# Even layer reordered around its loads and the sample's steps; final norm with features on partitions; last down projection in three parts

## Chip, cores and metric

The kernel runs on the 8 NeuronCores of one Trainium2 chip. Each core does the same program on its own prompt of 2048 tokens and on 16 of the 128 sample tokens; no core talks to another. The metric is the device time in microseconds (us) of the slowest core.

## What is computed

One inference step of a two-layer decoder trunk. D_MODEL is 1024, the feed-forward width 2816, 4 attention heads over 256 memory tokens. The reference, cut to what matters here:

```python
def _trunk(x, mem_k, mem_v, hist_a, hist_b, hist_d, pos0, W):
    for layer in range(2):
        h = _rmsnorm(x, W['norm_mix'][layer])
        if layer % 2 == 0:                         # the even layer
            p = h @ W['w_in_even'][i]              # 1024 -> 3 x 512
            za = p[..., :D_A] * sigmoid(p[..., D_A:2 * D_A])
            zb = p[..., 2 * D_A:]
            ca, ha = _causal_dwconv(za, hist_a[i], ...)       # 31 taps
            ya = silu(_layernorm(ca, ...))
            yb, hb = _multiscale_pool(zb, hist_b[i], ...)
            x = x + concatenate([ya, yb], axis=-1) @ W['w_out_even'][i]
        else:
            ...                                    # spatial gate and short conv
        x = x + _cross_attn(_rmsnorm(x, ...), mem_k[layer], mem_v[layer], ...)
        x = x + _swiglu(_rmsnorm(x, ...), w_gate, w_up, w_down)
    y = _rmsnorm(x, W['norm_final'])
```

It is run for the prompt (`mem_k`, `mem_v` computed from `mem_prompt` by `wk_x`, `wv_x`) and for the sample (keys and values from a cache, states of the convolutions from inputs). The outputs are y of both, the computed keys and values, and the new states.

## The kernel before

**Layout.** Features lie on partitions: the residual stream x of the prompt is four tiles `xT[0..3]` of 128 x 8 x 512 float32 (8 chunks of 128 features, 512 tokens each), that of the sample is `xS`, 128 x 8 x 16. Matmuls are bf16, 128x128 weights against 512 columns, 8 of them for one output chunk. They go to 8 PSUM banks `pb`, handed out in turn by `Table.bank`; whoever takes a bank waits until its last user's readers are done.

**Programs.** Each engine has one program, written out by hand: `pe_prog`, `act_prog`, `dve_prog`, `pool_prog` (loads that cast float32 to bf16, in POOL's DMA queue q0) and `sp_prog` (loads and stores without a cast, in SP's DMA queue q1). An engine runs its list strictly in order; `wait_ge` holds it until a semaphore of another has come far enough.

**Norms.** `act_sq` squares an x tile, `pe_rms` sums over features with a matrix of 1/1024 (8 matmuls), `act_rstd` takes Ln and Exp, and `dve_h` (L1700, 8 instructions) scales x into `hT`. A change between Ln/Exp, Sigmoid and Silu costs ScalarE a table load.

**Even layer**, per tile t of 512 tokens: `pe_in` (4 chunks c, for each an a, a g and a z group of 8 matmuls; weights `Win[c]`, loaded as win_e[c]); ScalarE's Sigmoid of g and copy of z; VectorE's `za`; the sliding sums `dve_pool`; SP copies `za` into the shifted layout `Z4`, in two halves of 16 DMAs of 67.5 KB (`sp_z4`, L457); `pe_pool` (4 matmuls) and `pe_conv` (128 matmuls, L790, which wait for their half of `Z4`); ScalarE's `act_conv`; LayerNorm (`pe_ln`, `act_ln`, `dve_lnvar`, `dve_lny`, `act_lny`); and `pe_out` with `Wout_e`, added to x by `dve_out` (L1718). A tile's `pe_in` runs ahead of the LayerNorm of the tile before it. `pe_kv` q = 0..7 makes the prompt's keys and values from `memT` and quarters `kvw` of wk_x and wv_x; `memT`, `kvw` and the staging of their output lie in the bytes of `xT[3]`, so x_t[3] is loaded when all eight are done (SP, L406). The sample's states lie in `xT[2]`, so x_t[2] is loaded when `dve_hist` has read them (SP, L399). The sample's own steps (`pe_in_sample`, `dve_sconv`, `pe_ln(S)`, `pe_pool_sample`, `pe_out_sample`, `pe_rms(x0, S)`) stand among tile 3's.

**Side work.** The weights `wsf` of the odd layer are masked by POOL (L510) behind all loads of the first feed-forward, and cast by VectorE (L1830) as a step of `dve_side`, in the order of its list, in the middle of that feed-forward.

**The end** (`pe_end`, `act_end`, `dve_end`): for the last three feed-forward chunks the tiles go one after the other. The final norm is by tokens: `pe_y` transposes 128 tokens x 1024 features of float32 into two banks with 8 matmuls (L1101), `act_y` squares them with a sum over the row (L1560) and takes Ln and Exp of 128 values (L1563, L1565), `dve_yscale` scales both banks (L2092) into one of 4 buffers, and SP stores 512 KB (L473). There are 17 such steps, 16 of the prompt and one of the sample. The last tile's down projection is done in two halves of 256 tokens.

## Time and profile before

| | us |
|---|---|
| median of 3 runs (lowest, highest) | 1901.52 (1899.7, 2103.4) |
| the profiled execution | 1900.7 |
| its span, core 2, the slowest | 1899.1 |
| spans of the eight cores | 1889.5 to 1899.1 |
| mean granted TensorE clock of the cores | 0.976 to 0.979 of full |
| busy on core 2: PE, VectorE, ScalarE, GpSimd | 1779.3, 845.1, 609.5, 114.4 |
| moved by DMA on core 2 | 135.5 MB |

PE is the matmul row of the profile. The profile gives for each engine a timeline (start, duration, line, what it wrote and read, how many, and in brackets how long the engine sat idle before it and what ended that), a chain of the work that ended last, and for any stretch the busy time of each engine with the granted clock (1.00 is 2.4 GHz, 0.50 is 1.2 GHz). All times count from the span's start.

### The profile page before, as it was taken

The numbers are of one execution on the slowest core, as the hardware profiler recorded it, in microseconds if no ns is written. First come the engines' busy times: TensorE is split into PE (matmuls) and PEld (weight loads), VectorE is DVE, ScalarE is ACT, GpSimd is POOL, SyncE is SP. The second block draws the span as 40 slices with busy tenths as digits, with TensorE's granted clock in tenths as the row PEclk, the third lists the DMA queues.
The fourth block names the chain that finished last, engine by engine and source line by source line (L and its number), as shares of the span: only waits on it lengthen the run. The fifth ranks groups of instructions, "written<-read, shape, count | busy, mean of one in ns | idle before, by whom it ended". The sixth has DMA issues, their size and how long they took to land.

```text
span 1899.1 us, 29229 instructions; the slowest of 8 cores (1889.5 to 1899.1 us)
## 1 busy us (share of the span) xinstructions
PE 1779.3 (94%) x10994; PEld 855.0 (45%) x10994; DVE 845.1 (44%) x1485; ACT 609.5 (32%) x1112; POOL 114.4 (6%) x176
## 2 busy tenths in 40 slices
PE   4798889998999999899999999999899999999996
PEld 1354334444444545444444444444444444444444
DVE  3455356445351242141387777454534324123246
ACT  2453656665211101101122122456531110110154
POOL 2010000010110100000100001001011000000000
PEclk9899889999999999999999999999999999999998
DMA  9764363544955553331350003544394424131013
GB/s 212 161 112 93 63 133 59 88 70 65 144 73 84 79 76 55 51 59 20 42 93 3 1 1 59 92 69 81 52 138 68 74 34 67 28 43 31 1 47 134
DMA packets 99292, 135.50 MB, mean 71 GB/s; under 512 B 7058, under 2 KB 71058, under 8 KB 98356
## 3 DMA queue, kind: packets, MB, share of 16 engines
q0 software_dynamic: 80144, 98.71, 34.5%
q1 hardware_dynamic: 17572, 32.65, 6.0%
q10 hardware_dynamic: 1440, 2.28, 0.4%
q8 instruction: 92, 1.51, 0.3%
q14 instruction: 44, 0.36, 0.1%
HBM read 210.33 MB, written 14.58 MB: 118 GB/s over the span
## 4 chain that ended last, share of the span: by engine, by line
PE 85%; ACT 4%; DVE 4%; DMA 3%; issue 3%; SPq 1%; DVEq 0%; POOL 0%; ACTq 0%; POOLq 0%
PE pb L637 81%; DMA xS<-x_st 1%; DMA W<-cv 1%; SPq L457 1%; PE pb L790 1%; PE pb L877 1%; DVE hA L1700 1%; DMA xT<-wv_x 1%; PE pb L971 1%; ACT W L1386 0%; PE pb L992 0%; PE pb L768 0%; ACT hA L1239 0%; DVE hA L2092 0%; PE pb L1101 0%
## 5 line engine op out<-in xcount | busy, mean ns | idle before, releaser
L637 PE MATMUL pb<-hA,slots 128*128 128x512 bf16 x4456 | 986.0, 381 | 15.3 <-DVE hA L1700 8.6
L637 PEld LDWEIGHTS pb<-hA,slots 128*128 128x128 bf16 x4456 | 433.8, 98 | 537.8 <-issue 36.3
L637 PE MATMUL pb<-W,slots 128*128 128x512 bf16 (+1 forms) x1456 | 310.5, 374 | 11.2 <-DVE hA L2092 5.8
L1495 ACT ACTIVATE W<-pb 128x512 f32<-128x512 f32 x168 | 100.3, 597 | 684.1 <-PE pb L637 669.4
L1987 DVE TENSOR_TENSOR W<-W,pb 128x512 bf16<-128x512 f32 x168 | 115.1, 687 | 458.2 <-PE pb L637 438.0
L2009 DVE TENSOR_TENSOR xT<-xT,pb 128x512 f32<-128x512 f32 (+1 forms) x264 | 174.1, 670 | 110.3 <-PE pb L637 110.0
L637 PEld LDWEIGHTS pb<-W,slots 128*128 128x128 bf16 x1456 | 141.6, 98 | 172.6 <-issue 16.4
L1700 DVE SCALAR_TENSOR_TENSOR hA<-xT,prm,W 128x512 bf16<-128x512 f32 x192 | 130.8, 745 | 99.9 <-ACT W L1262 99.9
L637 PE MATMUL pb<-slots 128*128 128x512 bf16 x512 | 113.1, 379 | 2.7 <-DVE xT L1718 2.7
L1718 DVE TENSOR_TENSOR xT<-xT,pb 128x512 f32<-128x512 f32 x128 | 82.9, 682 | 44.2 <-PE pb L637 44.1
L1239 ACT ACTIVATE hA<-xT 128x4096 bf16<-128x4096 f32 (+1 forms) x27 | 83.7, 3108 | 34.6 <-DMA xT<-x_t 17.4
L637 PEld LDWEIGHTS pb<-slots 128*128 128x128 bf16 x512 | 49.8, 98 | 61.0 <-issue 4.1
L637 PE MATMUL pb<-hA,ones_rms 128*128 128x512 bf16 x184 | 51.1, 428 | 22.8 <-ACT hA L1239 15.6
L1386 ACT ACTIVATE W<-pb,sm 128x256 f32<-128x256 f32 x128 | 58.8, 478 | 35.3 <-DVE sm L1874 35.3
L1874 DVE TENSOR_REDUCE sm<-pb 128x2 f32<-128x512 f32 x64 | 40.3, 681 | 59.4 <-PE pb L637 59.4
L637 PE MATMUL pb<-W,hA 128*128 128x512 bf16 x256 | 56.1, 379 | 0.0
L1372 ACT ACTIVATE W<-pb 128x512 bf16<-128x512 f32 x64 | 37.2, 599 | 42.3 <-PE pb L637 42.3
L1391 ACT ACTIVATE slots<-pb 128x1024 bf16<-128x1024 bf16 x32 | 32.7, 1021 | 43.1 <-PE pb L877 43.1
L637 PEld LDWEIGHTS pb<-hA,ones_rms 128*128 128x128 bf16 x184 | 18.2, 105 | 49.2 <-issue 34.4
L1886 DVE TENSOR_SCALAR W<-W,sm 128x256 bf16<-128x256 f32 x128 | 36.9, 351 | 5.4 <-DVE sm L1881 4.8
L637 PEld LDWEIGHTS pb<-W,hA 128*128 128x128 bf16 x256 | 25.0, 98 | 29.7
L790 PE MATMUL pb<-W,slots 128*32 128x512 bf16 x512 | 33.0, 421 | 3.2 <-DMA W<-W 2.9
(237 smaller groups left out, 1210.3 us busy)
## 6 DMA issues: line engine op xcount, KB each, us to landing
W<-ckt POOLq DMA_DIRECT2D x32, 512.0 KB, 5.2
W<-cv POOLq DMA_DIRECT2D x32, 512.0 KB, 6.8
slots<-w_gate POOLq DMA_DIRECT2D x12, 768.0 KB, 10.2
slots<-w_up POOLq DMA_DIRECT2D x12, 768.0 KB, 15.1
slots<-w_down POOLq DMA_DIRECT2D x6, 1536.0 KB, 23.6
W<-W SPq DMA_DIRECT2D x96, 67.5 KB, 5.9
xT<-x_t SPq DMA_DIRECT2D x6, 1024.0 KB, 10.4
slots<-w_in_odd POOLq DMA_DIRECT2D x10, 512.0 KB, 11.1
```

The costliest lines, as they stand in the source:

```text
L637: inst = p.e.matmul(out, lhsT=l, rhs=r, start=start and i == 0, stop=stop and i == n - 1)
L790: i = p.e.matmul(pb[b][32 * j:32 * j + 32, :], lhsT=CW[:, q * 16 + 4 * c + j, :], rhs=Z4[:, c, j, 4 * q:4 * q + 512], start=q == 0, stop=q ...
L1239: i = p.e.activation(out=hbuf(n, t)[:, ks, :], in_=xT[t][:, ks, :], func=AF.Square)
L1372: p.e.activation(out=qT[:, fc, :], in_=bk(("q", l, t, fc))[:, :], func=AF.Identity, scale=0.0625).then_inc(*T.tick("a_q", (l, t, fc), free ...
L1386: e.activation(out=Pun[r][:, h, :], in_=bk(("s", l, t, s, h // 2))[:, (h % 2) * 256:(h % 2) * 256 + 256], func=AF.Exp, bias=sm2[r][:, h:h ...
L1495: p.e.activation(out=silu_buf(p), in_=bk(("g", l, f, t))[:, :], func=AF.Silu).then_inc(*T.tick("a_silu", (l, f, t), frees=("g", l, f, t)))
L1700: i = p.e.scalar_tensor_tensor(out=hbuf(n, t)[:, k, :], in0=xT[t][:, k, :], scalar=prm[:, g0 + k:g0 + k + 1], in1=rstd_of(n, t), op0=ALU.m ...
L1718: p.e.tensor_tensor(out=xT[t][:, oc, :], in0=xT[t][:, oc, :], in1=bk(("out", n, t, oc))[:, :], op=ALU.add).then_inc(*T.tick("v_add", (n, t ...
L1874: inst = e.tensor_reduce(out=sm2[r][:, 2 * i:2 * i + 2], in_=bk(("s", l, t, s, i))[:, :].rearrange("p (h m) -> p h m", m=256), axis=AX.X, ...
L1886: inst = e.tensor_scalar(out=Pn[r][:, h, :], in0=Pun[r][:, h, :], scalar1=sm2[r][:, 8 + h:9 + h], scalar2=None, op0=ALU.mult)
L1987: p.e.tensor_tensor(out=act[:, f - g_first(g), t, :], in0=silu_buf(p), in1=bk(("u", l, f, t))[:, :], op=ALU.mult).then_inc(*T.tick("v_act" ...
L2009: p.e.tensor_tensor(out=xT[t][:, oc, tk], in0=xT[t][:, oc, tk], in1=bk(("d", l, g, t, oc, half))[:, tk], op=ALU.add).then_inc(*T.tick("v_a ...
```

## The change

1. **Start.** SP loads x of the sample first. POOL issues win_e[1..3] only when the first x tile has landed, and `memT` and what follows only when x_t[1] has; SP issues x_t[1] after win_e[1] instead of win_e[0]. POOL loads Wout_e ahead of kvw[1], and takes over the loads of x_t[2] and x_t[3] from SP.
2. **Tile 0.** Its pool and its convolution (in two halves) come ahead of all of tile 1's projection, the first half ahead of tile 1's norm. Tile 1's first chunk starts on each h as it is made. LayerNorm of tile 0 follows chunk 0, not chunk 1.
3. **Keys and values** 6 and 7 move from behind tile 2's projection to behind its chunk 1.
4. **Sample.** Its convolution, LayerNorm, pool and output projection move from tile 3's convolution to tile 2's norm, convolution and the end of tile 3's projection.
5. **wsf** is masked ahead of the loads of the last feed-forward unit and cast three steps later.
6. **End.** The final norm keeps features on partitions: a square of x into `hT`, 8 matmuls against 1/1024, Ln and Exp of 128 x 512, and a scaling of x in place, 8 instructions a tile. The outputs are `y_t` and `y_st` with features on partitions, put in order on the host. The last tile's down projection is done for 256, 128 and 128 tokens.

```diff
+PARTS = ((0, 256), (256, 128), (384, 128))
@@ sp_prog
+            e.dma_start(out=xS[:], in_=x_st[:, :, :]).then_inc(*T.land("d_xsmp", 0))
             for s in range(4):
                 e.dma_start(out=xT[0][:, 2 * s:2 * s + 2, :], ...)
-            e.dma_start(out=xS[:], in_=x_st[:, :, :]).then_inc(*T.land("d_xsmp", 0))
-            p.wait_ge("d_win0", 0)
+            p.wait_ge("d_win1", 0)
...
-                if t == 0:
-                    p.wait_ge("v_hist", "all")
-                    ... load of xT[2]
-                if t == 1:
-                    p.wait_ge("m_kv", 7)
-                    p.wait_ge("v_vp0", 7)
-                    ... load of xT[3]
+            for t in range(3):
+                for k in (0, 4):
+                    p.wait_ge("v_y", (t, k + 3))
+                    e.dma_start(out=y_t[t, :, k:k + 4, :], in_=xT[t][:, k:k + 4, :])...
+            for i, (lo, n) in enumerate(PARTS):
+                for k in ((0, 8),) if i == 0 else ((0, 4), (4, 8)):
+                    p.wait_ge("v_y", (3, i, k[1]))
+                    e.dma_start(out=y_t[3, :, k[0]:k[1], lo:lo + n], in_=xT[3][:, k[0]:k[1], lo:lo + n])...
@@ pool_prog
+            p.wait_ge("d_x3", 0)
             for c in (1, 2, 3):
                 e.dma_start(out=Win[:, c], in_=win_e[c])...
...
+            p.wait_ge("d_xt1", 0)
             e.dma_start(out=memT, in_=mem_t[:, :, :])...
             pool_kvw(p, 0)
+            pool_w(p, Wout_e, w_out_even[0], 0, 1024, "d_wout", 0)
             pool_kvw(p, 1)
-            pool_w(p, Wout_e, w_out_even[0], 0, 1024, "d_wout", 0)
+            p.wait_ge("v_hist", "all")
+            ... load of xT[2]
             for q in range(2, 8):
                 pool_kvw(p, q)
+            p.wait_ge("m_kv", 7)
+            p.wait_ge("v_vp0", 7)
+            for i in range(2):
+                p.wait_ge("d_stg%d" % i, 6 + i)
+            ... load of xT[3]
@@ pool_ffn
+                if l == 0 and u == LAST:
+                    p.wait_ge("d_wsf", 0)
+                    p.e.affine_select(out=wsf, in_=wsf, ...)
@@ pe_prog
+            pe_rms(p, "mix0", S)
             b = p.bank(("rms", "mix0", 0))
...
-            pe_rms(p, "mix0", S)
             pe_in(p, 0)
+            pe_pool(p, 0, (0, 1, 2))
+            pe_conv(p, 0, (0, 1))
             pe_rms(p, "mix0", 1)
-            pe_in(p, 1, (0,))
-            pe_pool(p, 0)
-            pe_conv(p, 0)
-            pe_in(p, 1, (1, 2, 3))
+            pe_pool(p, 0, (3,))
+            pe_conv(p, 0, (2, 3))
+            pe_in(p, 1)
...
                 if t == 2:
                     T.drop("evs")
+                    pe_ln(p, "a", S)
                 pe_rms(p, "mix0", t + 1)
...
+                if t == 2:
+                    pe_pool_sample(p)
                 pe_in(p, t + 1)
...
-                    pe_kv(p, 0, 6)
-                    pe_kv(p, 0, 7)
+            pe_out_sample(p, "m0", Wout_e, yS)
             pe_rms(p, "x0", 0)
             pe_out(p, "m0", Wout_e, yTe, 2)
             pe_pool(p, 3)
             pe_conv(p, 3)
             pe_rms(p, "x0", 1)
-            pe_ln(p, "a", S)
-            pe_pool_sample(p)
+            pe_rms(p, "x0", S)
             p.wait_ge("d_wq", 0)
             pe_q(p, 0, 0, 0, 3)
-            pe_out_sample(p, "m0", Wout_e, yS)
             pe_ln(p, "a", 3)
             pe_q(p, 0, 0, 3, 5)
-            pe_rms(p, "x0", S)
@@ pe_in
-                if t and c == (1 if t == 1 else 0):
+                if t and c == 0:
                     pe_ln(p, "a", t - 1)
+                if t == 2 and c == 1:
+                    pe_kv(p, 0, 6)
+                    pe_kv(p, 0, 7)
@@ pe_end (new)
+            for f in F_LAST:
+                pe_gu(p, 1, f, 0)
+            pe_down(p, 1, 3, S)
+            for f in F_LAST:
+                pe_gu(p, 1, f, 1)
+            pe_down(p, 1, 3, 0, (0, 4))
+            pe_fin(p, S)
+            pe_down(p, 1, 3, 0, (4, 8))
+            for f in F_LAST:
+                pe_gu(p, 1, f, 2)
+                if f == F_LAST[1]:
+                    pe_fin(p, 0)
+            pe_down(p, 1, 3, 1)
+            pe_down(p, 1, 3, 2, (0, 4))
+            pe_fin(p, 1)
+            pe_down(p, 1, 3, 2, (4, 8))
+            for f in F_LAST:
+                pe_gu(p, 1, f, 3)
+                if f == F_LAST[1]:
+                    pe_fin(p, 2)
+            pe_down_part(p, 0)
+            pe_down_part(p, 1)
+            pe_fin(p, 3, 0)
+            pe_down_part(p, 2)
+            pe_fin(p, 3, 1)
+            pe_fin(p, 3, 2)
+        def pe_fin(p, t, i=None):
+            b = p.bank(("fin", t, i))
+            p.wait_ge("a_fsq", (t, i))
+            ... 8 matmuls of ones_rms against the squares, 512, 256, 128 or 16 columns
@@ act_prog
+                if t == 2:
+                    sample = act_ln_sample(p, "a", aS[3], ...)   # waits v_sconv
+                    next(sample)
                 act_sq(p, "mix0", t + 1)
+                if t == 2:
+                    next(sample)                                 # waits m_ln (S)
                 act_rstd(p, "mix0", t + 1)
+                if t == 2:
+                    next(sample)                                 # waits v_lnt (S)
...
                 act_pooly(p, t); act_conv(p, t)
@@ act_end (the last tile)
+            act_fsq(p, 3, 0)
+            act_fg(p, 0)              # 8 scalings of 128 x 256 by norm_final
+            act_fsq(p, 3, 1)
+            act_frs(p, 3, 0)
+            act_fsq(p, 3, 2)
+            act_frs(p, 3, 1)
+            act_frs(p, 3, 2)
@@ dve_prog
+                if t == 2:
+                    dve_ln_sample(p, "a", aS[3])                 # behind dve_h(mix0, 3)
+                    dve_pool_sample(p)
                 dve_in(p, t + 1)
                 if t == 1:
                     dve_in_sample(p)
-                    dve_kv(p, 0, 6)
-                    dve_kv(p, 0, 7)
+                    dve_sconv(p)
@@ dve_side
+            yield
+            yield
+            yield
             p.wait_ge("p_wsf", 0)
@@ dve_end (the last tile)
+            p.e.tensor_tensor(out=xT[3][:, :, 0:256], in0=xT[3][:, :, 0:256], in1=fin_rstd(3, 0)...)   # one instruction
+            for i in (1, 2):
+                for k in range(8):
+                    p.e.scalar_tensor_tensor(out=x, in0=x, ...)  # 128 x 128 each
```

## Rows read from the trace of the kernel before

**Rows 1.** The page's first line: span of the profiled execution.
```profile
span 1899.1 us, 29229 instructions; the slowest of 8 cores (1889.5 to 1899.1 us)
```
**Rows 2.** Stretches: window, length, busy PE, PEld, DVE, ACT, POOL, clock, DMA, GB/s.
```profile
0.00:30.40 30.40, 4.32 (x17) 0.85 (x17) 7.46 (x9) 7.14 (x8) 9.74 (x26) 1.00 0.94 189
30.40:85.00 54.60, 41.55 (x265) 17.39 (x262) 29.65 (x60) 22.04 (x31) 0.00 (x0) 0.84 0.83 173
...
183.10:232.70 49.60, 36.90 (x245) 15.98 (x246) 13.12 (x24) 29.94 (x35) 0.00 (x0) 0.83 0.40 94
232.70:298.30 65.60, 53.15 (x449) 25.46 (x448) 37.81 (x69) 39.92 (x67) 4.44 (x7) 0.90 0.48 100
...
1780.00:1882.40 102.40, 96.61 (x619) 54.48 (x617) 46.65 (x88) 44.82 (x99) 0.00 (x0) 1.00 0.13 52
1882.40:1899.10 16.70, 4.99 (x43) 4.33 (x40) 8.90 (x19) 8.80 (x30) 0.00 (x0) 0.70 0.48 193
```
**Rows 3.** Timeline of ScalarE at the start: start, us, work, idle before.
```profile
24.16 1.06 ACT L1148 ACTIVATE hA<-xT 128x1024 bf16<-128x1024 f32 x1 [6.98 <-DMA xT<-x_t]
...
29.67 0.31 ACT L1231 ACTIVATE hS<-xS 128x128 bf16<-128x128 f32 x1 [1.79 <-DMA xS<-x_st]
```
**Rows 4.** DMA queues at 3 to 6 us: packets, MB, share of engines' time.
```profile
q1 hardware_dynamic: 193, 0.72, 88.0%
```
**Rows 5.** The same at 12 to 15 us.
```profile
q0 software_dynamic: 70, 0.35, 66.9%
q1 hardware_dynamic: 71, 0.26, 34.3%
```
**Rows 6.** Timeline of SP: when its DMAs are issued.
```profile
15.80 0.81 SPq L389 DMA_DIRECT2D xT<-x_t  x2
...
43.41 21.96 SPq L457 DMA_DIRECT2D W<-W  x32
...
178.09 0.81 SPq L406 DMA_DIRECT2D xT<-x_t  x2
...
1896.01 0.33 SPq L473 DMA_DIRECT2D y_p<-W  x1
```
**Rows 7.** Timeline of PE in the even layer.
```profile
30.40 7.88 PE L768 MATMUL pb<-hA,slots 128*128 128x512 bf16 x24
...
70.44 6.65 PE L637 MATMUL pb<-hA,slots 128*128 128x512 bf16 x24 [8.60 <-DVE hA L1700]
...
77.88 7.09 PE L790 MATMUL pb<-W,slots 128*32 128x512 bf16 x128
...
192.85 3.42 PE L637 MATMUL pb<-hA,ones_rms 128*128 128x512 bf16 x8 [9.80 <-ACT hA L1239]
...
203.65 6.58 PE L790 MATMUL pb<-W,slots 128*32 128x512 bf16 x64 [2.94 <-DMA W<-W]
...
236.76 15.66 PE L637 MATMUL pb<-hA,slots 128*128 128x512 bf16 x64 [2.25 <-ACT hA L1346]
...
266.30 1.90 PE L637 MATMUL pb<-hA,ones_rms 128*128 128x512 bf16 x8
...
298.31 1.89 PE L637 MATMUL pb<-hA,slots 128*128 128x512 bf16 x8 [0.42 <-ACT hA L1346]
```
**Rows 8.** Timeline of VectorE in the even layer.
```profile
73.18 0.20 DVE L1736 COPY W<-zaH 128x120 bf16<-128x120 bf16 x1 [2.99 <-DMA W<-W]
...
199.23 5.39 DVE L1700 SCALAR_TENSOR_TENSOR hA<-xT,prm,W 128x512 bf16<-128x512 f32 x8 [15.39 <-ACT W L1262]
```
**Rows 9.** Timeline of all engines in the first feed-forward, around the mask.
```profile
800.42 0.43 DVE L1830 CAST wsT<-W 128x512 bf16<-128x512 f32 x1 [18.50 <-POOL W L510]
...
801.59 13.60 PE L637 MATMUL pb<-W,slots 128*128 128x512 bf16 x50 [5.45 <-DVE W L1987]
```
**Rows 10.** Groups of instructions, 1779 to 1900 us: count | busy us, mean ns | idle.
```profile
L1101 PE MATMUL pb<-ident_f,xT 128*128 128x128 f32 x128 | 16.5, 273 | 0.3 <-DVE W L2092 0.3
...
L637 PE MATMUL pb<-W,slots 128*128 128x256 bf16 x96 | 11.1, 272 | 0.5 <-DVE hA L2092 0.5
```

413 lines of the change are left out of this document (207 added, 206 removed), and 1 row of the table SEMS.

## The prediction

> **What bounds the kernel now.** I read the page first, then the cores' spans, then TensorE's busy time by stretches, and the timelines wherever PE was short of busy. The page gives a span of 1899.1 us [rows 1], against 1900.7 for the profiled execution and 1901.5 for the median. PE is the bound nearly everywhere, so the question is where it isn't. The stretches [rows 2] say it: 26.1 us idle before 30.4 (first weights and x), 13.1 idle up to 85, 12.7 idle from 183.1 to 232.7, 12.5 idle up to 298.3, 5.8 idle in the end stage and 11.7 in the last 16.7 us. Where PE waits the clock falls too: 0.83 to 0.90 there against 1.00 at the end stage. One stall lies outside, near 800 us [rows 9]. The change touches just these places; behind each of them every load and wait is tied to PE's own progress, so a gain ahead moves all that follows.
>
> **1. Start: the first x tile.** Its last piece is squared at 24.16, and the first projection starts at 30.40 [rows 3, 7]. With both queues at work they move packet for packet, 70 against 71 in 3 us; q1, with x, then gets 0.26 MB in 3 us, and 0.72 when alone [rows 4, 5]. All of win_e[0..3] is queued in q0, so x goes at the slow rate to the end. With POOL holding back win_e[1..3], only win_e[0] (0.75 MB at 0.35 per 3 us: 6.4 us) is alongside. The 2.3 MB ahead of x's end then take 6.4 us for 0.56 MB and 7.3 us for the rest at the fast rate; with some 3.5 us until packets flow, x lands at about 17.3, 6.9 earlier. Bounds: 15 to 20. The rest: x of the sample now comes first. Today the sample's norm stands ahead of the projection and its square starts at 29.67 behind a DMA [rows 3], so PE starts about 1.5 us after h is ready. Together 8.3: PE starts at 22.1.
>
> Held-back weights: win_e[1] is issued at 17.4. Before, win_e[0] needed from 1.6 to 15.8 with x beside it [rows 6]; alone I take 7 us, landing 25. Chunk 0 takes 7.88 [rows 7], so it is wanted at 30. win_e[2] and [3] follow at 31 and 38 beside x_t[1], wanted at 35 and 40: hidden, by only 2 to 4 us. That is the thin place of this part.
>
> **2. Tile 0's convolution.** It needs the Z4 copies. SP issued the 32 in 43.41 to 65.4, 0.63 us each, and the last landed at 73.18, 8 us behind its issue [rows 6, 8]: the engines are then full of Wout_e's packets. Now issue starts 8 us earlier, but Z4 stands in q1 behind x_t[1] and the histories, and total DMA work until about 70 us is the same; what I gain is that Z4 meets more of the small packets of memT and kvw[0]. I get the first half at 55.5 and the second at 66 (bounds 52 and 62; 62 and 73, no gain at all). On PE: projection of tile 0 ends 45.6; pool; idle until 55.5; 64 matmuls, cold (64 took 6.58 after a wait, 128 warm ones 7.09 [rows 7]), to 62; norm 1 to 64.5; second half 66 to 71; then tile 1's chunk 0, whose h was made meanwhile (5.39 us [rows 8], no 8.60 us wait as at 70.44 [rows 7]) to 76. Before, the same work (norm, chunk 0, pool, convolution) was done at 77.88 + 7.09 = 85.0. So 9.0 us ahead so far, 8.3 of them from part 1; bounds 3 and 13. LayerNorm 0 one chunk earlier saves another 1 us of the wait for it in front of tile 0's output projection.
>
> **3. Tiles 2 and 3.** x_t[3] is issued at 178.09 [rows 6], since the cast of key/value quarter 7 stands behind VectorE's whole tile; PE waits 9.80 for its square and then runs 8 matmuls in 3.42 instead of 1.90 [rows 7]. SP's Z4 copies stand behind it, which costs 2.94 and a cold half convolution (6.58 for 64, warm 3.5) [rows 7]. With quarters 6 and 7 behind chunk 1 the load goes out at about 165 (on the old clock), the square is ready when PE is, and all of 9.8 + 1.5 + 2.9 + 3.0 = 17.2 goes. What comes instead:
> - The key/value work sits between chunks, so LayerNorm 1 is 1 us late: -1.
> - The sample's LayerNorm takes a bank ahead of tile 3's norm, and the third chunk of tile 2's convolution takes the same bank eight turns later. VectorE frees it only behind its 8 instructions of h (5.39 [rows 8]). PE wants it 4 us before that: 4 us and a cold half, -5.5. ScalarE stands behind the same wait, with its pool and convolution outputs of tile 2 queued; they are done just as LayerNorm 2 wants them.
> - The sample's output projection now stands behind tile 3's chunk 3 and waits for Silu of tile 2 (which ended the 2.25 wait at 236.76 [rows 7]) and then the sample's own: about 5 us there, -5 against 2.25 before plus the 1.9 norm that filled it.
> - Gained behind: VectorE has caught up when tile 3's pool comes (5 us of waits for L1718 and its bank), and the five small sample steps between tile 3's norm and q (266.30 + 1.90 to 273.6, 5.4 us), plus their cold matmuls, are gone from there.
> Following the order from tile to tile on the old clock: convolution 2 ends 199.6 (was 210.2), output projection 2 starts 232 (236.8), convolution 3 ends 256 (266.3), and the output projection of tile 3 starts at 281.5 (298.31 [rows 7]): 16.8 us. Bounds 9 and 21: nothing of the late stalls filled, or the bank wait absent.
>
> **4. The mask.** VectorE sits 18.50 us at the cast, PE 5.45 of it, and 50 matmuls then take 13.60 instead of 50 x 0.216 = 10.8, partly cold [rows 9]. POOL masked behind all loads of the feed-forward. Masked before the last unit's loads, whose own wait ends later, it is done near 774, long before a cast that comes three steps later. Gain 5.4 + 2.6 = 8.0 (5.4 to 8.2).
>
> **5. The end.** Gone from PE: 17 x 8 transposes at 0.11 us each, the rate at which they issue (16.5 us busy for 128 [rows 10] overlaps), 14.9 us, of which 12 steps (10.4) lie before 1882.4, and the 5.8 of idle time there [rows 2], which is PE waiting for banks that L2092 freed late. New before the last down matmul: three norms of 8 x 512 at 1.75 (1.90 by its row [rows 7]), one of 256 columns 0.9 and the sample's 0.3: 6.4; and about 1.2 of waiting for the last Silu, which stands behind norm 2's Ln and Exp. The down projection itself costs the same (96 matmuls of 256 columns 11.1 [rows 10]; I take 0.06 for 128 columns). So the last matmul ends at 1882.4 - 10.4 - 5.8 + 6.4 + 1.2 = 1873.8. Behind it: one add 0.7; VectorE then scales 2048 elements in one instruction and 16 times 128. By 5.39 / 8 = 0.67 per 512 [rows 8] that is 2.3 to 2.7 and 16 x 0.2 = 3.2; then the store, 3.1 as before (1896.01 to 1899.1 [rows 6, 1]). 9.5 us if stores keep up. They may not: 2.1 MB of the last tile leave in rows of 1 KB and 512 bytes within 4 us; by Z4's packets that is 9 to 10 us of engine time, ending 15 behind the last matmul. I take 12. End 1885.8: 13.3 us (bounds 9 and 17).
>
> The Trainium skill ("DMA: Bandwidth & Descriptors", Measured) puts transfers of 64 KB to 1 MB at 32% to 78% of peak on the load side; by its 6.15 us for 1 MB the last tile's 2 MB would need some 12 us from its first issue and the gain would be about 11. The trace here has no store of 512-byte rows.
>
> **Sum.** 8.3 + 0.7 + 1.0 + 16.8 + 8.0 + 13.3 = 48.1. The profiled execution took 1900.7 and would take 1852.6; on the median 1853.4. I say 1853 us, 2.5% less. From 298 to 1780, but for the mask, I cost the change at nothing: the same order, with cache and weight loads triggered by PE's own steps (DMA waits there total 2 us). 2% is 38 us, about what a measurement of this kernel can tell from no change.
>
> **Rivals.**
> - A: Z4 lands no earlier than before, since it keeps its place in a saturated queue, or the held-back weights make PE wait for chunk 2 or 3. For it: 8 us from issue to landing [rows 8], and a slack of 2 to 4 us. Against: fewer bytes stand ahead. The start gives 0 to 3 instead of 10: 1860 to 1863.
> - B: the sample's steps in ScalarE's and VectorE's strict order delay the prompt more than they fill. For it: three waits of ScalarE on VectorE around tile 3's norm; against: they hide behind matmuls at that place. It would give back another 8 to 10: 1862.
> - C: attention takes back part of the gain, because POOL's cache loads start behind convolution 3 (10 us earlier) while attention starts 17 earlier. 6 us: 1859.
> - D: the tail is set by stores in 512-byte rows, 5 us more: 1858.
> - E, slower than before: the chain x tile, win_e[1], x_t[1], memT, Wout_e is now serial. Before, everything was queued by 11 us and the last of it landed near 72, so each load waited 50 us in line. If the loads wait that long behind each gate, Wout_e lands not near 70 but beyond 98 + 48 = 146, the point from which PE, which wants it at 98, loses more than all the gains. At 155 us: 1862 + 48 = 1910. Against: the wait was for bytes, and the bytes have not grown.
> The same page (Rules for kernel authors) says to issue a DMA early and wait late, as the fixed setup cost overlaps; a gate gives up that overlap. By it each of the three gates costs about 2 us of idle engines, which would put Z4 6 us later and give 1858. No run here shows a gate yet; the chance of it is counted in A's.
>
> **Chances.** The forecast 0.57, A 0.13, B 0.10, C 0.06, D 0.10, E 0.04. The forecast, C and D are faster by over 2% (under 1863.5), and a good half of A and of B when they fall short of their worst, less what two of them together cost: 0.77. Within 2%: 0.19. Slower: 0.04. The range takes in A to D singly and their pairs, down to the favourable bounds: 1842 to 1869.
>
> **What would show it.** Right: first x piece complete near 17 and first projection near 22; PE idle near 47 to 55; no wait at tile 3's norm, but one of some 4 us inside convolution 2 released by VectorE and one of some 5 ahead of the sample's output projection; output projection of tile 3 near 271; no wait at wsT; last matmul of the down projection 12 to 15 us ahead of the end. Wrong: a DMA releasing PE at chunk 1 to 3 of tile 0, Wout_e later than 98, ScalarE or VectorE releasing PE again and again between 185 and 270, or DMA waits in attention.

## The result and the profile after

The changed kernel takes 0.9872 of the time before (95% interval 0.9848 to 0.9895): 1.3% less, which counts as no change at 2%. Its runs took 1875.3 and 1877.3 us, those before 1899.7 to 1901.5 (runs in which one die ran at a lower clock are left out here and below). The forecast was 1853 with a range of 1842 to 1869: about half of the 48 us came.

Some words used below: q0 and q1 are POOL's and SP's DMA queues. Out m0 t is the output projection of tile t. POOL's gates are its new waits for x_t[0] and for x_t[1]. Cold matmuls run at the lower clock after PE has waited (granted clock 0.50 from 50 to 60 us here), warm ones at full clock: 64 of the convolution take 3.64 us warm and 5.3 to 6.6 when they begin cold. The letters of theories and rivals are those of the expectation printed above each result.

The page of the changed kernel:

```profile
span 1873.7 us, 28943 instructions; the slowest of 8 cores (1863.9 to 1873.7 us)
...
PE 1770.3 (94%) x10962; PEld 846.6 (45%) x10962; DVE 841.9 (45%) x1469; ACT 597.9 (32%) x1037; POOL 116.5 (6%) x180
```

Its stretches, with the columns of [rows 2]:

```profile
0.00:22.60 22.60, 4.41 (x16) 0.84 (x16) 5.90 (x7) 7.52 (x10) 4.62 (x19) 1.00 0.74 152
22.60:89.30 66.70, 44.25 (x261) 18.34 (x262) 30.45 (x61) 21.74 (x29) 6.22 (x9) 0.80 0.94 190
...
770.00:815.00 45.00, 45.00 (x252) 21.02 (x251) 16.00 (x24) 4.26 (x8) 3.22 (x4) 1.00 0.45 70
...
1859.70:1873.70 14.00, 1.21 (x16) 0.92 (x16) 7.19 (x18) 4.72 (x9) 0.00 (x0) 0.68 0.67 225
```

PE starts 7.8 us earlier, but in the second stretch it is idle for 22.4 us; the same work (tile 0, tile 1's first chunk) had 13.1 idle in 54.6 us before [rows 2]. Its timeline there and in the rest of the even layer:

```profile
22.64 8.19 PE L756 MATMUL pb<-hA,slots 128*128 128x512 bf16 x24 [2.51 <-DVE hA L1753]
30.67 15.92 PE L625 MATMUL pb<-hA,slots 128*128 128x512 bf16 x72
53.70 1.44 PE L789 MATMUL pb<-W,poolw 128*128 128x512 bf16 x3 [7.12 <-DMA poolw<-pool_b_w]
61.96 5.61 PE L780 MATMUL pb<-W,slots 128*32 128x512 bf16 x64 [6.81 <-DMA W<-W]
...
78.03 6.10 PE L780 MATMUL pb<-W,slots 128*32 128x512 bf16 x64 [8.42 <-DMA W<-W]
84.06 5.35 PE L756 MATMUL pb<-hA,slots 128*128 128x512 bf16 x24
...
178.33 15.66 PE L625 MATMUL pb<-hA,slots 128*128 128x512 bf16 x64 [2.78 <-ACT hA L1370]
194.03 1.89 PE L625 MATMUL pb<-hA,ones_rms 128*128 128x512 bf16 x8
...
204.49 6.02 PE L780 MATMUL pb<-W,slots 128*32 128x512 bf16 x64 [4.14 <-DVE aS L1906]
...
238.30 1.85 PE L625 MATMUL pb<-yS,slots 128*128 128x16 bf16 x64 [5.14 <-ACT yS L1391]
...
293.25 7.07 PE L625 MATMUL pb<-hA,slots 128*128 128x512 bf16 x32 [0.52 <-ACT hA L1370]
```

Three DMA waits stand where tile 0's pool and convolution now are. The first is for `poolw`, the others for the halves of `Z4`. Tile 1's first chunk ends at 89.4 (84.06 + 5.35), where the same work was done at 85.0 before (77.88 + 7.09 [rows 7]); the out projection of tile 3 starts at 293.25 against 298.31 [rows 7].

The two profiled executions by five stretches between fixed places of PE's program (the last unit's sample part starts at 1778.51 before and 1764.66 after):

| stretch | before | after | gain | predicted |
|---|---|---|---|---|
| start to first projection | 30.40 | 22.64 | 7.8 | 8.3 |
| to out m0 0 | 77.13 | 89.23 | -12.1 | 1.7 |
| to out m0 3 | 190.78 | 181.38 | 9.4 | 16.8 |
| to the last unit's sample part | 1480.20 | 1471.41 | 8.8 | 8.0 |
| to the end | 120.59 | 109.04 | 11.6 | 13.3 |
| sum | 1899.1 | 1873.7 | 25.4 | 48.1 |

The cores differ by 10 us, nearly all of it from the even layer, so the experiments are compared by means over all eight cores of one profiled execution: I read the start of out m0 0 and out m0 3 and of the last unit's sample part from each core's timeline. The changed kernel and the two experiments that start exactly like it (e8, e12) have out m0 0 at 109.3, 108.8 and 107.4: a difference of 2 us there says nothing, one of 3 begins to.

| kernel | out m0 0 | out m0 3 | last unit | span, mean | time |
|---|---|---|---|---|---|
| before | 106.5 | 293.7 | 1772.3 | 1894.1 | 1900.1 |
| after | 109.3 | 288.0 | 1759.2 | 1868.2 | 1876.3 |
| e1 old order of tiles 0, 1 | 106.0 | 284.4 | 1756.4 | 1865.5 | 1874.3 |
| e2 POOL's loads behind Z4 | 96.7 | 275.1 | 1747.0 | 1856.1 | 1862.1 |
| e3 histories behind Z4 | 101.4 | 280.2 | 1752.1 | 1861.2 | 1867.5 |
| e4 poolw first | 105.5 | 284.2 | 1755.8 | 1864.9 | 1873.2 |
| e5 = e2 + e3 + e4 | 94.8 | 273.8 | 1746.4 | 1855.5 | 1863.4 |
| e6 before + mask's move | 105.7 | 292.5 | 1762.2 | 1883.4 | 1890.8 |
| e7 after, old even layer | 105.6 | 291.9 | 1762.4 | 1871.4 | 1876.9 |
| e8 two sample waits away | 108.8 | 286.8 | 1758.3 | 1867.4 | 1873.1 |
| e9 all that helped | 96.2 | 269.1 | 1740.5 | 1848.5 | 1852.7 |
| e10 after without the gate | 106.7 | 285.5 | 1757.7 | 1866.8 | 1874.2 |
| e11 before + e2's gate | 106.6 | 294.2 | 1773.6 | 1895.3 | 1900.9 |
| e12 end order | 107.4 | 285.9 | 1757.6 | 1865.5 | 1873.5 |
| e13 e5's loads, old order | 99.4 | 277.4 | 1749.9 | 1858.9 | 1866.5 |
| e14 e5 without the gate | 97.7 | 276.6 | 1748.3 | 1857.4 | 1865.6 |

With the mask moved, out m0 3 to the last unit takes 1470 to 1473 us in all kernels: what is gained ahead is kept.

### The profile page after: what moved, and what is told of

It is laid out like the page before. It is cut to its first block, busy times and chain, and to the rows that moved or that the text cites. A ratio compares the mean times of both kernels' runs of the same rounds, so it can differ in the third digit from the quotient of the medians.

```text
span 1873.7 us, 28943 instructions; the slowest of 8 cores (1863.9 to 1873.7 us)
## 1 busy us (share of the span) xinstructions
PE 1770.3 (94%) x10962; PEld 846.6 (45%) x10962; DVE 841.9 (45%) x1469; ACT 597.9 (32%) x1037; POOL 116.5 (6%) x180
## 4 chain that ended last, share of the span: by engine, by line
PE 85%; ACT 4%; DVE 4%; DMA 4%; issue 2%; SPq 1%; DVEq 0%; ACTq 0%; POOLq 0%
PE pb L625 81%; SPq L450 1%; DMA W<-cv 1%; DVE hA L1753 1%; DMA W<-W 1%; DMA xT<-x_t 1%; PE pb L867 1%; PE pb L780 1%; PE pb L756 1%; DMA xT<-wv_x 1%; PE pb L961 1%; ACT W L1414 0%; PE pb L982 0%; ACT hA L1370 0%; DVE W L1942 0%
## 5 line engine op out<-in xcount | busy, mean ns | idle before, releaser
L625 PE MATMUL pb<-W,slots 128*128 128x512 bf16 (+2 forms) x1504 | 308.8, 366 | 1.7 <-DVE W L2043 1.7
L2064 DVE TENSOR_TENSOR xT<-xT,pb 128x512 f32<-128x512 f32 x248 | 168.1, 686 | 108.6 <-PE pb L625 108.3
L1753 DVE SCALAR_TENSOR_TENSOR hA<-xT,prm,W 128x512 bf16<-128x512 f32 x192 | 130.8, 745 | 106.7 <-ACT W L1282 106.7
L1771 DVE TENSOR_TENSOR xT<-xT,pb 128x512 f32<-128x512 f32 x128 | 83.0, 682 | 47.6 <-PE pb L625 47.4
L625 PEld LDWEIGHTS pb<-slots 128*128 128x128 bf16 x512 | 50.0, 98 | 61.5 <-issue 4.9
L625 PE MATMUL pb<-hA,ones_rms 128*128 128x512 bf16 (+2 forms) x232 | 56.0, 388 | 11.7 <-ACT hA L1523 7.2
L1419 ACT ACTIVATE slots<-pb 128x1024 bf16<-128x1024 bf16 x32 | 32.7, 1021 | 44.6 <-PE pb L867 44.6
L625 PEld LDWEIGHTS pb<-W,hA 128*128 128x128 bf16 x256 | 25.0, 98 | 29.8
## 6 DMA issues: line engine op xcount, KB each, us to landing
W<-W SPq DMA_DIRECT2D x96, 67.5 KB, 4.9
```

Source lines behind the costliest of these rows:

```text
L625: inst = p.e.matmul(out, lhsT=l, rhs=r, start=start and i == 0, stop=stop and i == n - 1)
L1753: i = p.e.scalar_tensor_tensor(out=hbuf(n, t)[:, k, :], in0=xT[t][:, k, :], scalar=prm[:, g0 + k:g0 + k + 1], in1=rstd_of(n, t), op0=ALU.m ...
L1771: p.e.tensor_tensor(out=xT[t][:, oc, :], in0=xT[t][:, oc, :], in1=bk(("out", n, t, oc))[:, :], op=ALU.add).then_inc(*T.tick("v_add", (n, t ...
L2064: p.e.tensor_tensor(out=xT[t][:, oc, :], in0=xT[t][:, oc, :], in1=bk(("d", l, g, t, oc))[:, :], op=ALU.add).then_inc(*T.tick("v_add", ("d" ...
```

## The experiments

**e1: order or loads?** PE, ScalarE and VectorE take tiles 0 and 1 as before; the loads are the new ones.

```diff
             pe_in(p, 0)
-            pe_pool(p, 0, (0, 1, 2))
-            pe_conv(p, 0, (0, 1))
             pe_rms(p, "mix0", 1)
-            pe_pool(p, 0, (3,))
-            pe_conv(p, 0, (2, 3))
-            pe_in(p, 1)
+            pe_in(p, 1, (0,))
+            pe_pool(p, 0)
+            pe_conv(p, 0)
+            pe_in(p, 1, (1, 2, 3))
```

> The changed kernel with its new loads, and with the old order of tiles 0 and 1 on TensorE, ScalarE and VectorE: tile 1's norm and its first chunk ahead of tile 0's pooling and convolution. Theory L (the transfers set the end: the second half of Z4 lands at 78 us whatever TensorE does meanwhile): the convolution still waits for its second half until about 78 us, but the first chunk's 24 matmuls (5.3 us) fill part of the 22.4 us of waits, so out m0 0 starts at about 106.5 instead of 111.9 and the time falls by 5 us, to about 1870. Rival O (the new order itself is what loses: by it TensorE starves and all that stands behind it is late): the whole 13 us that the prediction missed come back, about 1862. Rival N (the order makes no difference): 1875.

Measured 1874.3 us, ratio 0.986 (0.9841 to 0.9879). Out m0 0 is at 106.0, some 2.5 us ahead, and the convolution's later part still starts at 76.90. That is Theory L's mechanism at half its size (by the time alone, Rival N's 1875 fits as well): the order isn't what lost the 12 us.

**e2, e3, e4: what makes Z4 late.** One edit each.

```diff
 e2, pool_prog
-            p.wait_ge("d_xt1", 0)
+            for half in range(2):
+                p.wait_ge("d_z4%d" % half, (0, 3, 3))
             e.dma_start(out=memT, ...)
 e3, sp_prog: the loads of hstA, hstB, hstD
-            ahead of the first sp_z4
+            behind tile 0's two sp_z4
 e4, pool_prog
             p.wait_ge("d_x3", 0)
+            e.dma_start(out=poolw[:], ...)
             for c in (1, 2, 3):
                 ...
-            e.dma_start(out=poolw[:], ...)
```

> The changed kernel, but POOL issues memT, the two kvw pieces and Wout_e only when both halves of tile 0's Z4 have landed, not when x_t[1] has. Theory C (Z4's pieces on SP's queue are slowed by what POOL's queue moves beside them from 46 us on): the first half lands at about 57 instead of 62, the second at about 67 instead of 78, tile 1's first chunk ends about 10 us earlier (79), and the time falls by 8 to 10 us to about 1866; memT and the first kvw piece land by 73 and Wout_e by 85, all before they are wanted (102 and 109). Rival Q (Z4's pieces are slow by themselves or by what stands ahead of them on their own queue): the second half still lands at 76 to 78, and the time is 1875, or above where a held-back weight is then waited for.

> The changed kernel with the three histories (1.5 MB) issued behind tile 0's Z4 pieces on SP's queue instead of ahead of them. Theory Q (what stands ahead of Z4 on its own queue sets its landing): the first half lands 6 us earlier (1.5 MB at some 250 GB/s), so the convolution starts at about 56, which is just behind poolw (53.4); the second half lands 4 to 6 us earlier, at about 73; the time falls by some 4 us to 1871. The histories then land at about 77, and VectorE, which takes them ahead of tile 1's first chunk, could give back up to 3 us. Theory C (POOL's queue beside it is what slows Z4): the second half lands at 76 to 78 and the time is 1875 or up to 3 us above.

> The changed kernel with the 128 KB of poolw issued ahead of win_e[1..3] instead of behind them. It lands by about 25 us, so the first pooling matmul doesn't wait (7.1 us of wait for poolw gone). Theory L (Z4 lands last, and its wait only takes over): the convolution's first wait grows from 6.8 to about 14 us, it starts at 62 as before, and the time is within 1 us of 1875. Rival P (poolw's wait is in series with the others, as the three waits stand one behind the other on TensorE): 7 us are gained, 1868.

e2: 1862.1 us, 0.9799 (0.9782 to 0.9816), out m0 0 12.6 us ahead of after; more than the 8 to 10 expected. e3: 1867.5, 0.9825 (0.9802 to 0.9849), 7.9 ahead where 4 was expected. e4: 1873.2, 0.9859 (0.984 to 0.9879), 3.8 ahead where one theory said 0 to 1 and the other 7. PE on e2's slowest core:

```profile
59.57 6.52 PE L781 MATMUL pb<-W,slots 128*32 128x512 bf16 x64 [3.45 <-DMA W<-W]
...
68.07 3.64 PE L781 MATMUL pb<-W,slots 128*32 128x512 bf16 x64
```

So C and Q are both right: the bytes that POOL's queue moves beside Z4 make it late, and so do those ahead of it in its own queue. The DMA queues of the changed kernel from 45 to 48 us, and from 72 to 78 us:

```profile
q1 hardware_dynamic: 338, 0.89, 89.1%
q0 software_dynamic: 216, 0.05, 18.1%
...
q0 software_dynamic: 1099, 0.76, 91.9%
q1 hardware_dynamic: 66, 0.06, 3.6%
```

In the first pair, q0 is `poolw` alone: 0.05 MB in 216 packets against 338 of q1. Of the 32.7 us from its issue at 20.7 to its landing at 53.4, 20.3 pass until win_e[3], ahead of it in the same queue, has landed (41.0); the other 12.4 are its own, beside x_t[1], the histories and Z4. In e5, ahead of win_e[1..3], it lands 4.4 us behind its issue. In the second, the tail of Z4 (66 packets) waits among Wout_e's and kvw[1]'s 1099. The Trainium skill says that each engine alternates between its queues packet by packet ("DMA: Bandwidth & Descriptors", Queues, rings and completion order); where both queues are full the counts agree (107 against 104 packets from 39 to 42 us); 66 against 1099 aren't such an alternation over all engines, and why Z4's last packets are spread over 6 us stays open.

**e5: the three together.**

> Three moves of loads together in the changed kernel: POOL's memT, kvw pieces and Wout_e only behind tile 0's Z4 (as in e2), the histories behind Z4 on SP's queue (as in e3), poolw ahead of win_e[1..3] (as in e4). Theory I (with its queue free, Z4 lands a few us behind the last of its issues, which SP puts out at 0.6 us each, half 0's 16 from 36.0 to 45.6 and half 1's to 56): the halves land at about 50 and 60, the convolution starts at 50, tile 1's first chunk at about 65, and the time is about 1856, 19 under the changed kernel and 6 under e2. Rival S (the gains of the three, 13.2, 7.7 and 1.0 us, simply add): 1853. Rival M (one of the three carries it all): 1862.

Measured 1863.4 us (0.9834; the interval, 0.9751 to 0.9917, is wide because of one run of 1888). PE on e5's slowest core:

```profile
51.32 5.32 PE L782 MATMUL pb<-W,slots 128*32 128x512 bf16 x64 [2.63 <-DMA W<-W]
...
60.22 3.64 PE L782 MATMUL pb<-W,slots 128*32 128x512 bf16 x64 [1.53 <-DMA W<-W]
64.02 5.13 PE L758 MATMUL pb<-hA,slots 128*128 128x512 bf16 x23 [0.16 <-issue]
...
79.45 11.86 PE L627 MATMUL pb<-hA,slots 128*128 128x512 bf16 x47 [3.40 <-DVE W L1797]
```

Theory I holds for Z4: starts at 51 and 60 (50 and 60 expected), tile 1's first chunk at 64 (65). A piece of Z4 now lands 3.1 us behind its issue in the median; in the changed kernel it took 12.5 for the first twelve, 8.5 for the eighteen issued up to 59.6 and 16.3 for the last. In e5 the seventeen issued from 47 us on, when x_t[1] has landed, arrive as fast as SP sends them:

```profile
DMA to landing us min/median/max: 2.0/2.1/4.0
```

But only 1.9 us reach out m0 0 beyond e2, no more than the spread, and none the time (1856 expected), which is Rival M's: VectorE now waits for the late histories ahead of tile 1's first `za`, and PE 3.40 us behind it. A wait was bought for a wait.

**e6, e7: the parts alone.** e6 is the kernel before with the mask's move; e7 is the changed kernel with the old even layer, except that POOL's wait for x_t[0] ahead of win_e[1..3] stayed in, which the expectation doesn't say.

> The kernel before with the wsf mask's move alone (POOL's select into the feed-forward part, VectorE's copy three side steps later). The prediction's part 4: 8.0 us under the kernel before, about 1892.5. Rival (the select sits under the feed-forward part's matmuls wherever it stands): no gain, 1900.

> The changed kernel with the whole even layer of the kernel before (loads, order of the tiles and of the sample): it keeps only the mask's move and the new end. If the parts add as the two profiles split them (even layer 5.1, mask and the stretch to the end 8.8, end 11.5 of 25.4 us), it is 20.3 us under the kernel before: 1880. Rival (the even layer's reordering is worth nothing in the whole, or more than its 5.1 us, because it shifts what follows): 1875 in the first case, 1885 or above in the second.

e6: 1890.8 us, 0.9947 (0.9929 to 0.9964); the stretch with the mask is 1469.7 long instead of 1478.5, so 8.8 us, and the prediction's 8.0 stands. e7: 1878.1 and 1875.8 us, where after has 1875.3 and 1877.3. All that e7 takes back of the even layer is 3.9 us at out m0 3 and 3.2 us of span in the means, and can't be seen in the time; the gate that stayed in can account for 1.8 more (e7 against before at out m0 3), within the spread. e7 also shows by its leftover what the gate alone does. PE on its slowest core:

```profile
21.87 6.91 PE L757 MATMUL pb<-hA,slots 128*128 128x512 bf16 x24 [0.29 <-DVE hA L1740]
33.55 18.25 PE L626 MATMUL pb<-hA,slots 128*128 128x512 bf16 x72 [4.77 <-DMA slots<-win_e]
56.24 3.34 PE L626 MATMUL pb<-hA,ones_rms 128*128 128x512 bf16 x8 [4.45 <-ACT hA L1252]
68.18 7.64 PE L626 MATMUL pb<-hA,slots 128*128 128x512 bf16 x24 [8.59 <-DVE hA L1740]
```

The first projection is 8.5 us ahead of [rows 7], tile 1's first chunk only 2.3.

**e8: the sample's two waits.**

```diff
-            pe_out_sample(p, "m0", Wout_e, yS)
             pe_rms(p, "x0", 0)
             pe_out(p, "m0", Wout_e, yTe, 2)
+            pe_out_sample(p, "m0", Wout_e, yS)
 dve_prog, t == 2 (and dve_out_sample behind dve_out(2))
+                    dve_ln_sample(p, "a", aS[3])
                 dve_h(p, "mix0", t + 1)
-                    dve_ln_sample(p, "a", aS[3])
```

> The changed kernel with the two new waits of its third part taken away by order: the sample's out projection behind out m0 2 on TensorE and VectorE (it waited 5.1 us for the sample's last ScalarE step), and the sample's LayerNorm on VectorE ahead of tile 3's eight norm steps, which frees the PSUM bank that the convolution of tile 2 waited 4.1 us for. If these waits lie in series on TensorE: attention starts 9 us earlier and the time is 1866. Rival (they only cover others: yTe of tile 2, the norm of tile 3, or x0's norms are late next): at most half, 1871 to 1875.

Measured 1873.1 us, from one run; out m0 0 to out m0 3 takes 178.0 us in the means, after has 178.7. Both waits are gone, two others stand in their place (2.36 us for the sample's pool, 5.81 ahead of its projection), and nothing is gained. PE and VectorE of e8, core 3:

```profile
202.56 0.24 PE L795 MATMUL pb<-bS,poolw 128*128 128x16 bf16 x4 [2.36 <-DVE bS L1919]
...
250.85 1.85 PE L625 MATMUL pb<-yS,slots 128*128 128x16 bf16 x64 [5.81 <-DVE xT L1772]
```

```profile
233.99 0.19 DVE L1795 TENSOR_TENSOR zaP<-pb,W 128x30 f32<-128x30 f32 x1 [4.08 <-ACT W L1315]
...
244.73 5.38 DVE L1754 SCALAR_TENSOR_TENSOR hA<-xT,prm,W 128x512 bf16<-128x512 f32 x8
250.03 4.86 DVE L1772 TENSOR_TENSOR xT<-xT,pb 128x512 f32<-128x512 f32 x8
```

From 233.99 to 254.8 VectorE has no gap above 0.3 us: tile 3's `za` and sliding sums, x0's norm of tile 0, then the adds of out m0 2. PE now waits for the first of these adds to free a bank. The rival holds.

**e9: what helps, together.** e5 and e8; the histories' work behind tile 1's chunk 0 on VectorE; the adds of tile 2 ahead of x0's norm; e12's end.

```diff
+            dve_in(p, 1, (0,))
             dve_hist(p)
-            dve_in(p, 1)
+            dve_in(p, 1, (1, 2, 3))
...
+            dve_out(p, "m0", 2)
             dve_out_sample(p, "m0")
             dve_h(p, "x0", 0)
-            dve_out(p, "m0", 2)
```

> Everything that the runs point to, in one kernel: the three moves of loads of e5; VectorE's work on the histories one chunk later (it held up tile 1's first chunk by 3.4 us in e5); the two orders of e8, with VectorE's adds of tile 2's out projection ahead of x0's norm of tile 0 (in e8 TensorE waited 5.8 us for the first of them); and ScalarE's and VectorE's order of e12 at the end. Means over the eight cores: e5 has out m0 0 at 94.8 us, out m0 3 at 273.8 and the span at 1855.5. If the waits lie in series: out m0 0 at 92, out m0 3 at 266 (2.8 less there, and 5 at the sample), the end 0.7 shorter, the span at 1847 in the mean, and the time some 9 us under e5, about 1853. Rival (VectorE is full between 234 and 255 us, so that a wait only moves): out m0 3 at 271 and the time at 1858.

Measured 1852.7 us, ratio 0.9742 (0.9729 to 0.9755): faster than the kernel before, and 24 us (1.3%) under the changed one. The time is the 1853 expected, but in part by luck: out m0 0 and out m0 3 are 4 and 3 us later in the means than expected (92 and 266). Out m0 0 to out m0 3 takes 172.9 us instead of 178 to 179. PE on its slowest core:

```profile
62.11 6.46 PE L782 MATMUL pb<-W,slots 128*32 128x512 bf16 x64 [4.38 <-DMA W<-W]
...
96.34 3.57 PE L627 MATMUL pb<-xT 128*128 128x256 bf16 x16 [3.47 <-DMA xT<-wk_x]
...
233.78 1.76 PE L627 MATMUL pb<-yS,slots 128*128 128x16 bf16 x64 [0.50 <-DVE xT L1774]
```

The sample's wait shrank from 5.81 to 0.50: with the adds first, e8's two edits pay. Ahead of out m0 0 it is no better than e5 (96.2 against 94.8, within the spread): the 3.4 us for `za` are gone, and `kvw[1]`, which is issued behind Wout_e and both behind Z4, is waited for 3.47 instead.

**e10, e14: is the early start worth anything?** e10 takes POOL's `p.wait_ge("d_x3", 0)` out of the changed kernel, e14 out of e5.

> The changed kernel without POOL's wait for x_t[0] ahead of win_e[1..3]: these 2.3 MB share the queues with x_t[0] again. Theory G (the first projection's start counts): the first projection starts at about 30 us as in the kernel before instead of 22.6, and the 8 us come through to out m0 0 (117 in the mean over the cores instead of 109.3) and to the time (1883). Theory Z (Z4's landing sets tile 0's convolution, and the queues carry the same bytes by then): the first projection starts at 30, but the convolution of tile 0 starts within 2 us of where it did, out m0 0 is at 109 to 111, and the time is 1875 to 1877.

> e5 without POOL's wait for x_t[0]: whether the 8 us of the earlier first projection, which e10 found to be worth nothing while Z4 landed late, are worth something once Z4 is not late. Theory S (they are in series then: Z4's pieces can be issued only when za is made from the projections): the first projection starts at 30 to 33 instead of 22.4, the two halves of the convolution start at 59 and 68 instead of 51 and 60, and out m0 0 is at 102 instead of 94.8; time 1868. Rival (the queues' bytes set Z4 here too): out m0 0 within 2 us of 94.8, time 1861.

e10: 1874.2 us, ratio 0.9883 (0.984 to 0.9926, wide because of one run of 1895). PE on its slowest core:

```profile
34.58 7.91 PE L755 MATMUL pb<-hA,slots 128*128 128x512 bf16 x24 [2.51 <-DVE hA L1752]
...
69.01 6.06 PE L779 MATMUL pb<-W,slots 128*32 128x512 bf16 x64 [10.32 <-DMA W<-W]
...
77.05 3.64 PE L779 MATMUL pb<-W,slots 128*32 128x512 bf16 x64
```

The first projection comes 12 us later than in the changed kernel (8 expected), and the second half of the convolution 1 us earlier, without a wait: by 80 us the queues of both have carried the same bytes (190 GB/s). Out m0 0 is at 106.7, not 117. Theory Z holds: in the changed kernel the gate's 8 us are worth nothing. One thing moves with the gate: without it `poolw` lands at 46.0 instead of 53.4, which is worth 3 to 4 us by e4. Against e4, where `poolw` isn't late either, the gate is worth 1.2 us (105.5 to 106.7), within the spread.

In e14 (1865.6 us, 0.9808, 0.9788 to 0.9827) the first projection is at 24.5 to 25.9 on the eight cores, not at 30 to 33. What differs from e10 in the first 20 us is `poolw`, which stands ahead of win_e[1..3] in q0 (memT and what follows are issued only from 41.9 on in e10, when x_t[0] has long landed). The queues from 14 to 18 us, of e10 and of e14:

```profile
q0 software_dynamic: 86, 0.48, 72.6%
q1 hardware_dynamic: 83, 0.31, 29.0%
...
q1 hardware_dynamic: 276, 0.99, 75.0%
q0 software_dynamic: 372, 0.15, 32.2%
```

Beside the small packets of `poolw` x_t[0], in q1, gets 0.99 MB instead of 0.31, and its last piece lands at 21.1 instead of 29.8. So this order nearly replaces the gate. Out m0 0 is 2.9 us later than e5's, the first projection 2.6 us in the means: once Z4 isn't late the start seems to count, about one for one. On core 3 the last wait on the way is 5.36 us for kvw[1], which POOL issues behind Z4. The Trainium skill has the rule to issue a DMA early and wait for it late ("DMA: Bandwidth & Descriptors", Rules for kernel authors). Here it is outweighed by sharing: issuing win_e[1..3] early gains nothing clear of the spread in e10 and loses 2.9 us in e14, and issuing memT, kvw and Wout_e early is what e2 wins 12.6 us by not doing.

**e11: the same cure for the kernel before.**

> The kernel before, with one edit: POOL issues memT, the kvw pieces and Wout_e (3.5 MB) only when both halves of tile 0's Z4 have landed. There TensorE waited 4.5 and 8.6 us for x_t[1] and its norm at 53.8 to 70.4 us, behind these loads. Theory C (loads issued early, that nothing wants before 100 us, cost the transfers wanted now): x_t[1] lands some 7 us earlier, out m0 0 moves from 106.5 to about 100 in the mean over the cores, and the time falls by 6 us to 1895. Rival (x_t[1] is on its own queue and not slowed by POOL's): no gain, 1901, or slower where Wout_e is late.

Measured 1900.9 us, ratio 1.0004 (0.9994 to 1.0014): nothing. My expectation had misread the wait. ScalarE of the kernel before:

```profile
53.92 0.60 ACT L1298 ACTIVATE W<-pb 128x512 f32<-128x512 f32 x1 [1.07 <-PE pb L637]
54.41 3.61 ACT L1239 ACTIVATE hA<-xT 128x4096 bf16<-128x4096 f32 x1
```

Tile 1's squares follow the last copy of tile 0 without a gap, so x_t[1] had been there; the 4.5 and 8.6 us are the norm's own chain. In the old order PE wants Z4 at 77.9 and it landed at 73.2 [rows 8]; with e11's gate it lands at 64.7, and nothing waits for it. The new order wants it from 50 on.

**e12: the end.** ScalarE: `act_fsq`, `act_frs` for each part in turn, no `act_fg`; VectorE scales all three parts with gain and scale together.

> The changed kernel with another order in the last 20 us: ScalarE makes each part's scale right behind that part's squares and leaves out its eight gains of part 0, and VectorE scales part 0 in eight steps with gain and scale together. The stretch from the last feed-forward group's sample part to the end is 109.1 us in every kernel with the new end. Worked out from the profile's rows: last VectorE step at 1868.2 instead of 1869.0, so the stretch becomes 108.3 to 108.5, and the time falls by 0.7 us, less than timing can tell. Rival (the last store sets the end wherever the steps lie): 109.1.

The last unit's sample part to the end takes 108.0 us in the mean instead of 109.1: 1.1 gained, a little more than worked out. Time 1873.5 us, ratio 0.9855 (0.984 to 0.987), which can't tell it. VectorE of after and of e12:

```profile
1862.46 2.29 DVE L2135 TENSOR_TENSOR xT<-xT,W 128x2048 f32<-128x2048 f32 x1 [1.96 <-ACT W L1620]
1864.67 4.29 DVE L2142 SCALAR_TENSOR_TENSOR xT<-xT,prm,W 128x128 f32<-128x128 f32 x16
```

```profile
1857.37 7.45 DVE L2136 SCALAR_TENSOR_TENSOR xT<-xT,prm,W 128x256 f32<-128x256 f32 x24
```

In after, VectorE waits 1.96 us for the scale of part 0, which ScalarE makes behind eight gains (3.3 us in all) and a table load; in e12 it has no wait.

**e13: the order's own worth, under good loads.**

> The loads of e5 (the best start) under the old order of tiles 0 and 1 on the three engines (as in e1): how much of the gain at out m0 0 is the new order's. In e5 it stands at 94.8 us in the mean over the cores, in the kernel before at 106.5. Theory S (once Z4 lands by 60 us, the new order fills the 13 us of TensorE's idle time around tile 1's norm, 4.5 and 8.6 us in the kernel before): the idle time is back, tile 1's first chunk runs from 57 to 65, pooling and convolution follow without a wait, out m0 0 is at 98 to 99 and the time 3 to 4 us above e5. Rival (the new order's own waits for Z4 and for histories cost as much as the idle time that it fills): out m0 0 within 1 us of e5's 94.8.

Measured 1866.5 us, ratio 0.9815 (0.9796 to 0.9834), 3.1 above e5; out m0 0 at 99.4, 4.6 later. PE, core 0:

```profile
52.37 3.18 PE L627 MATMUL pb<-hA,ones_rms 128*128 128x512 bf16 x8 [4.45 <-ACT hA L1259]
59.41 8.22 PE L757 MATMUL pb<-hA,slots 128*128 128x512 bf16 x24 [3.86 <-DVE hA L1754]
```

The idle time around tile 1's norm is back, as Theory S says. So of the 11.7 us by which e5 leads the kernel before at out m0 0, the order carries 4.6, and the gate 2.9 (e14); taken out together they need not add. e13 also has the histories' work on VectorE behind tile 1's chunk 0, which e5 has not; against e9, which has it too, the order carries 3.2.

## Why the prediction was wrong, step by step

**1. The start: right.** 8.3 predicted, 7.8 measured; last x squared at 17.9, first projection at 22.64, and chunks 1 to 3 without a DMA wait on the slowest core. Chunk 3 is the thin place that the prediction names: three other cores wait 0.5 to 1.1 us for win_e[3], and e5's slowest 2.0. What was wrong is what it was taken to be worth. I let it through to the sum one for one; e10 shows that it was worth nothing here.

**2. Tile 0's convolution: the step that failed.** "I get the first half at 55.5 and the second at 66" was 62 and 78, outside its bounds for the second half (62 to 73). Two errors are in it.
- "Total DMA work until about 70 us is the same" doesn't hold. Both kernels have moved the same by 80 us, but not by 70. The stretches, before and after:

```profile
0.00:70.00 70.00, 31.31 (x120) 11.77 (x120) 30.57 (x56) 19.68 (x23) 9.74 (x26) 0.90 1.04 215
16.00:20.00 4.00, 1.01 (x2) 0.14 (x2) 0.00 (x0) 1.06 (x1) 0.00 (x0) 1.00 1.05 208
...
0.00:70.00 70.00, 37.40 (x188) 14.29 (x188) 25.38 (x48) 22.82 (x30) 9.74 (x26) 0.88 0.97 199
16.00:20.00 4.00, 2.90 (x6) 0.41 (x6) 0.00 (x0) 2.58 (x3) 1.61 (x3) 1.00 0.29 94
```

  By 70 us that is 13.9 MB instead of 15.1. At 16 to 20 us, between x_t[0] and win_e[1..3], the engines are busy for 0.29 of the time: the idle time behind a gate that the prediction counted in A's chance. And memT, kvw and Wout_e (3.5 MB), issued from 46 us on and not from 6, land up to 80.0 instead of 72.1, so that they run beside Z4 to its end; I took these packets for small. Z4's last piece is issued at 61.5 instead of 64.8 and lands at 77.8 instead of 73.0. The larger part of the lateness is the sharing: e2 is as idle at 16 to 20 us (0.17), holds these loads back until Z4 is in, and Z4 has landed at 62.5. That puts out m0 0 at 96.7 in the means, 9.8 ahead of the kernel before, where I had forecast 10 (9.0 + 1.0), and on its slowest core the convolution starts at 59.6 and 68.1. The mechanism was right; the landing it needed isn't in the changed kernel. One reading of the kernel before was off as well: the 8 us of Z4's last piece there were put down to engines full of Wout_e's packets, but from 66 to 73 us q0 moved 0.23 MB and q1 0.73, mostly Z4's own.
- `poolw` was left out. It stands behind win_e[1..3] in both kernels; the gate moved them all, so that it lands at 53.4 instead of 47.0, and the new order wants it at 46.6 instead of 76.9. That is 7.1 us of wait, and its many small packets slow the others (e4: 3.8 us, of which 1 to 2 may be spread).

LayerNorm 0 one chunk earlier gained nothing: the wait ahead of out m0 0 is 1.69 us in both kernels, where I had taken 1.0 off it. Rival A named this place, but let the start give 0 to 3 us; it gave -4.3 (7.8 - 12.1).

**3. Tiles 2 and 3: the mechanism right, the size 9.4 instead of 16.8.** The wait of 9.80 for tile 3's norm is gone (194.03, no wait), the bank wait came at 4.14 (4 predicted), the sample's at 5.14 (5 predicted). The loss is ahead of them. From out m0 0 to out m0 1 I let the path grow by 1 us; it grew by 4.9 (107.53 to 169.07 before, 111.87 to 178.33 after): 2.8 of waiting for LayerNorm 1's Silu, 1.1 up to chunk 0 (0.3 more of waiting for kvw, and a quarter that then runs cold), 0.9 for a cold chunk 0. The same wait then left the 64 matmuls of out m0 1 cold, 15.66 instead of 13.98, and the stretch from there to the end of convolution 2 gained 9.0 where the prediction has 11.6. After that the places fit within 1.3 us. Undoing the two new waits alone gains nothing (e8), since VectorE is full behind them; with its adds moved they give 5 to 6 (e9).

**4. The mask: right.** 8.8 measured (e6; 8.0 predicted).

**5. The end: right in kind, 11.6 instead of 13.3.** The last down matmul came 8.9 us sooner from the last unit on (8.6 predicted). The tail behind it is 14.0 us, 12 predicted. Against the 9.5 that I had worked out for a tail without slow stores it has three terms more: VectorE's wait of 1.96 for ScalarE (the order that e12 changes), 4.29 instead of 3.2 for the 16 scalings, and 4.7 instead of 3.1 from the last scaling to the end. Only the last is Rival D's, and it is 1.6 us, not 5.

The misses by place: -0.5 at the start, -13.8 up to out m0 0, -7.4 up to out m0 3, +0.8 at the mask, -1.7 at the end, which with rounding is the way from 48.1 to 25.4. Rival B isn't borne out: in its place, from out m0 1 to out m0 3, 3.5 us are missing, not 8 to 10, and undoing its steps alone gains nothing (e8). Nor is Rival C: the stretch behind the even layer gives nothing back.
